# Filling products placed ahead of a recurrent mixer's key turning and first level scores; router logits in two column halves

### What is the reference?

```python
def chunk_gla(q, k, v, log_f, s0):                       # in chunks
    cum = jnp.cumsum(log_f, axis=3)
    diff = cum[:, :, :, :, None, :] - cum[:, :, :, None, :, :]
    decay = jnp.where(tri, jnp.exp(jnp.where(tri, diff, 0.0)), 0.0)
    scores = jnp.einsum('bhntd,bhnsd,bhntsd->bhnts', q, k, decay)
    o_intra = jnp.einsum('bhnts,bhnsv->bhntv', scores, v)
    q_in = q * jnp.exp(cum)
    k_out = k * jnp.exp(cum[:, :, :, -1:, :] - cum)
    kv = jnp.einsum('bhnsd,bhnsv->bhndv', k_out, v)
...
        xl = xl + g1l * (jnp.concatenate([a_lat, b_lat, c_lat], axis=-1) @ w_out[layer])
        h2l = (rms_norm(xl, norm2_gain[layer]) * (1.0 + sc2l) + sh2l).reshape(-1, D_MODEL)
...
def hierarchical_moe(h, w_rg, b_rg, w_re, b_re, w_gate, w_up, w_down):
    g_logits = h @ w_rg + b_rg                            # 4 groups
    e_logits = (h @ w_re + b_re)...                       # 4 x 8 experts: 36 logits in all
```

### Which lines change?

In the mixer's stage the share of the decays goes from 10 to 15 on the scale of 235, which puts all parts of the chain behind it 5 shares later against the projections; and the first two score products of the levels get the position 0.06 of their part in place of 0 and 0.0375. In the last projection the logits of even feature tiles go to PSUM partitions 0 to 36 and those of odd ones to 64 to 100; ScalarE copies one half out and VectorE the other; and in place of the transposes four products with a matrix of two identities one above the other add the halves as they turn them.

```diff
-        small = stack.enter_context(nc.sbuf_tensor("m_small", [P, n + 3 * N_LOGITS + 1 + 2 * TT], F32, side="right"))
+        small = stack.enter_context(nc.sbuf_tensor("m_small", [P, n + 4 * N_LOGITS + 2 + 2 * TT], F32, side="right"))
...
+        self.pairs = small[:, n:n + N_LOGITS + 1]
...
-    acc, raw, n_lg = K.rstd[:, 1], K.tmp[:N_LOGITS + 1, 0], N_LOGITS + 1
+    acc, raw, n_lg = K.rstd[:, 1], K.rstd[:, 0], N_LOGITS + 1
+    side = lambda x: slice(x * HD, x * HD + n_lg)
...
-            nc.tensor.matmul(K.psum[:n_lg, LOGITS], pre.gained[:, k], x[:, k], start=(k == 0), stop=False)
+            nc.tensor.matmul(K.psum[side(k % 2), LOGITS], pre.gained[:, k], x[:, k], start=(k < 2), stop=False)
         eng.wait_ge(sem["added"], KD - 2)
-        nc.tensor.matmul(K.psum[:n_lg, LOGITS], pre.last, acc, start=False, stop=False)
+        nc.tensor.matmul(K.psum[side(0), LOGITS], pre.last, acc, start=False, stop=True)
         eng.wait_ge(sem["squared"], KD)
-        nc.tensor.matmul(K.psum[:n_lg, LOGITS], pre.last, K.tmp[:, (KD - 1) % 2], start=False, stop=True).then_inc(sem["logits"], 1)
+        nc.tensor.matmul(K.psum[side(1), LOGITS], pre.last, K.tmp[:, (KD - 1) % 2], start=False, stop=True).then_inc(sem["logits"], 1)
         eng.wait_ge(sem["lifted"], 1)
+        eng.wait_ge(sem["lifted_too"], 1)
+        eng.wait_ge(sem["paired"], 2)
         for t in range(TT):
-            m = nc.tensor.transpose(K.psum[:, BACK, t * n_lg:(t + 1) * n_lg], raw[:, t * P:(t + 1) * P], K.ident[:n_lg, :n_lg])
+            m = nc.tensor.matmul(K.psum[:, BACK, t * n_lg:(t + 1) * n_lg], raw[:, t * P:(t + 1) * P], pre.pairs, start=True, stop=True)
...
+        nc.gpsimd.tensor_tensor(pre.pairs, K.ident[:, 0:n_lg], K.ident[:, HD:HD + n_lg], ALU.add).then_inc(sem["paired"], 1)
+        yield 0.9
+        eng.wait_ge(mixed, TT)
+        nc.gpsimd.memset(raw, 0.0).then_inc(sem["paired"], 1)
...
+        eng.wait_ge(sem["paired"], 2)
+        eng.wait_ge(sem["logits"], 1)
+        nc.vector.tensor_copy(raw[side(1)], K.psum[side(1), LOGITS]).then_inc(sem["lifted_too"], 1)
...
-        nc.scalar.activation(raw, K.psum[:n_lg, LOGITS], ACT.Copy).then_inc(sem["lifted"], 1)
+        nc.scalar.activation(raw[side(0)], K.psum[side(0), LOGITS], ACT.Copy).then_inc(sem["lifted"], 1)
...
     def tensor(eng, sem):                      # of the level scores
         for i in range(n_items):
             for m in range(2):
-                yield (i + 0.3 * m) / n_items
+                yield max(0.06, (i + 0.3 * m) / n_items)
...
         (74, hgrn_logs(nc, K, f, e, k, c, e_tot)),
-        (10, hgrn_decays(nc, K, q, k, c, e, q_in, e_tot)),
+        (15, hgrn_decays(nc, K, q, k, c, e, q_in, e_tot)),
```

More of the change, by code:

```diff
@@ L1634, in __init__ @@
         n += N_LOGITS + 1
+        self.pairs = small[:, n:n + N_LOGITS + 1]
+        n += N_LOGITS + 1
         self.rate, self.std = small[:, n:n + TT], small[:, n + TT:n + 2 * TT]
@@ L1723, in scalar @@
         nc.scalar.activation(pre.rate, pre.rate, ACT.Exp, scale=-0.5)
-    return Program(["loaded", "small", "zeroed", "gained", "shifted", "done", "taken", "squared", "added", "logits", "lifted", "back", "rooted"],
+    return Program(["loaded", "small", "zeroed", "gained", "shifted", "done", "taken", "squared", "added", "logits", "lifted", "lifted_too", "paired", "back", "rooted"],
                    sync=sync, gpsimd=gpsimd, tensor=tensor, vector=vector, scalar=scalar)
```

### What did one profiled run look like?

How to read it: one execution, slowest core, us unless ns; L and a number is a source line. 1 busy time by engine, 2 the same in 40 slices (tenths; PEclk the granted TensorE clock), 3 DMA queues, 4 the chain that set the end, 5 groups by cost and what they waited for, 6 DMA issues and landing times. The chain is left out here.

```text
span 2107.2 us, 32314 instructions
## 1 busy us (share of the span) xinstructions
PE 1958.1 (93%) x13230; PEld 1364.8 (65%) x13230; DVE 985.6 (47%) x1956; ACT 622.1 (30%) x1322; POOL 355.6 (17%) x304
## 2 busy tenths in 40 slices
PE   8999999988999999998998898897899999999997
PEld 5885767745666567686997664684785555445542
DVE  5772076724543325477636777738743221111103
ACT  4551163241223222442123255325223111111111
POOL 5442103202310323340002100201300000000001
PEclk9999999999999999998999998899889999999999
DMA  4222201200101972120113110000017999999997
GB/s 170 91 82 78 80 22 54 80 26 21 41 22 41 403 279 87 40 71 30 42 61 111 35 29 31 2 2 31 2 68 329 410 426 430 429 427 428 430 428 317
DMA packets 51682, 325.89 MB, mean 155 GB/s; under 512 B 6352, under 2 KB 9040, under 8 KB 33232
## 3 DMA queue, kind: packets, MB, share of 16 engines
q1 hardware_dynamic: 48224, 311.75, 37.4%
q10 hardware_dynamic: 2160, 7.87, 0.9%
q0 software_dynamic: 1152, 4.19, 0.5%
HBM read 311.73 MB, written 9.96 MB: 153 GB/s over the span
## 5 line engine op out<-in xcount | busy, mean ns | idle before, releaser
L4093 PE MATMUL psum<-m_ring,m_xg 128*64 128x512 f32 x944 | 207.2, 593 | 7.2 <-DMA m_ring<-in_w_in 7.2
L4093 PEld LDWEIGHTS psum<-m_ring,m_xg 128*64 128x64 f32 x944 | 68.4, 137 | 142.0 <-issue 141.9
L4075 PEld LDWEIGHTS psum<-m_sel,m_htok 128*128 128x128 f32 x1024 | 118.3, 194 | 13.7 <-issue 12.2
L4075 PE MATMUL psum<-m_sel,m_htok 128*128 128x128 f32 x1024 | 122.7, 279 | 1.4 <-DVE m_sel L4066 1.4
L4103 DVE TENSOR_TENSOR m_hid<-rstd,psum 64x512 f32<-64x512 f32 x32 | 22.1, 690 | 215.7 <-ACT rstd L4099 215.7
L4099 ACT ACTIVATE rstd<-psum 64x512 f32<-64x512 f32 x32 | 18.9, 589 | 300.5 <-PE psum L4093 300.5
L4118 PE MATMUL psum<-m_ring,level 128*64 128x512 f32 x432 | 98.0, 604 | 3.0 <-DMA m_ring<-in_w_down 2.3
L4181 POOL DMA_INDIRECT m_ring<-expert_rows,m_pos x8 | 7.7, 969 | 466.4 <-DMA expert_rows<-tmp 464.3
L289 PE MATMUL psum<-h,wring 128*128 128x256 f32 x336 | 82.3, 389 | 4.0 <-POOL n_v L262 2.0
L444 PE MATMUL psum<-wring,h 128*128 128x128 f32 x704 | 83.5, 277 | 0.7 <-ACT n_k L350 0.5
L832 PE MATMUL psum<-wring,h 128*128 128x512 f32 x192 | 82.6, 592 | 0.0
(11 more groups left out here) (774 smaller groups left out, 4133.9 us busy)
## 6 DMA issues: line engine op xcount, KB each, us to landing
m_ring<-in_w_in SPq DMA_DIRECT2D x59, 2048.0 KB, 25.3
m_ring<-in_w_down SPq DMA_DIRECT2D x54, 1024.0 KB, 27.8
wring<-in_w1f SPq DMA_DIRECT2D x60, 512.0 KB, 3.5
ada_ring<-in_w_ada SPq DMA_DIRECT2D x12, 2048.0 KB, 12.6
wring<-in_w2f SPq DMA_DIRECT2D x31, 512.0 KB, 3.5
x<-in_w_in SPq DMA_DIRECT2D x5, 2048.0 KB, 22.1
x<-in_w_down SPq DMA_DIRECT2D x10, 1024.0 KB, 28.9
expert_rows<-tmp ACTq DMA_DIRECT2D x15, 512.0 KB, 10.0
```

Source lines behind the costliest of these rows:

```text
L4075: m = nc.tensor.matmul(K.psum[:, GATHER + k // 4, at:at + n], h_tok[:, t, k * P:(k + 1) * P], W.sel[:, t].rearrange("p s n -> p (s n)")[:, ...
L4093: m = nc.tensor.matmul(K.psum[i * SLOTS:(i + 1) * SLOTS, UP + s], W.xg[:, k, s], w[i], start=(k == 0), stop=(k == KD - 1))
```

### How long did it take before?

| what | value |
|---|---|
| median of 3 runs | 2108.89 us (2107.81 to 2112.14) |
| profiled execution, its own time | 2109.18 us |
| span of the profile | 2107.2 us |
| TensorE busy | 1958.1 us (93%) |
| VectorE busy | 985.6 us (47%) |
| granted TensorE clock, mean | 0.966 |

### Did it help?

New time over old: 0.9921, so faster.

The changed kernel takes 2091.01 us (median of 6 runs, 2085.31 to 2096.32) against 2108.35 us for the kernel before (6 runs, 2105.6 to 2113.23). The ratio is 0.9921 with a 95% interval of 0.9903 to 0.9939: 17.3 us less by the medians, 13 to 20 us by the interval. The two profiled executions differ by 20.2 us (spans 2107.2 and 2087.0 us).

The account below looks back on a forecast made before the run. The prediction took TensorE to bound the kernel in the mixer's stage. From 2108.9 us it took 9 us for that stage (idleness and clock) and 3.5 us for the logits: about 2096.5 us, range 2090 to 2104.

Parts of the forecast that it names:

- Idleness: Mixer's stage, TensorE's waits before the key turning (4.0 us) and first level scores (4.6 us): some 7 of 8.6 us go.
- The clock: Mixer's stage, around TensorE's two waits: about 4.4 us lost to missing granted clock, perhaps 2.5 us of it won back.
- The two shifts: Mixer's stage, filler moved ahead: five shares of 235 stand for about 4.2 us, the position 0.06 for about 3.0 us.
- The stage's end moves by all of it: Mixer's stage: 12.67 us of filler stood behind the chain, so the stage's end should move by the whole about 9 us.
- The way to a slower kernel: Mixer's stage end: VectorE delays the chain beyond 12.67 us of filler, TensorE waits some 7 us more, about 2113 us; slower: 0.03.
- The logits: Last projection: twenty instructions at 0.22 us save 4.2 us, turning gives back about 0.4; the end comes about 3.5 us earlier.
- Later stages: Stages behind the mixer's: they just start earlier; no size of their own was given.

### Why was the prediction right, and which sizes it missed?

**The main cause.** The kernel became faster because TensorE no longer stands still in front of the key turning and the first level scores. It waited 4.0 and 4.65 us there, and behind both waits ran at a lower clock. With the two edits of the mixer alone the stage fell from 253.94 to 240.05 us and the kernel from 2108.83 to 2093.45 us, ratio 0.9936 (0.9917 to 0.9955).

**The number.** The prediction named 2096.5 us with a range down to 2090; 2091.01 us lies 1 us inside it. It forecast 12.4 us less and 17.3 were measured (13 to 20), so the path was right and the size too small.

**Idleness.** The prediction took some 7 of 8.6 us of waits away. The waits between 940 and 1000 us sum to 10.4 us before (4.0, 4.6, 1.3, 0.5) and to 2.8 us after (1.2, 1.2, 0.4): 7.6 us. A wait of 1.0 us for VectorE came in later. Over the whole stage the idle time fell from 16.3 to 9.5 us, by 6.9 us. Right.

**The clock: too small.** The prediction reckoned 4.4 us lost to the low clock and 2.5 us won back. The granted clock from 955 to 980 us was 0.73 before and 1.00 after, so all of it came back. With products nobody reads put into the two waits, in the old order, the clock was 1.00 too and the stage was 5.59 us shorter. Four groups of instructions behind the waits ran in 7.86 us in place of 12.79. Among them, 16 score instructions took 1.16 against 2.08 us; from 974 to 979 us the granted clock was 1.00 against 0.50, that is 2.4 GHz against 1.2. This term is 4.9 us where 2.5 was put down. The Trainium skill, "TensorE: Matmul & The Clock Gate", Part 1, "What's actually happening", says that the throttled state is the default and activity lifts it. The run with unread products agrees: 0.73 without them, 1.00 with them.

**The two shifts: sized by length, which is not how they act.** The prediction gave 5 shares of 235 about 4.2 us of filler and the position 0.06 about 3.0 us. It took them from "197 us of projections", which is the sum of the projections' shares (113 and 84) and not a measured time. And positions only decide between whole groups of products, of 1.7 and 3.5 us. Two groups of 16 instructions, 6.9 us by their starts, came to stand directly ahead of the turning. With the 5 shares alone, and the scores at their old position, the stage took 245.89 us, and 16 score instructions still came after a wait of 4.96 us. The position put two groups of 1.8 and 1.9 us ahead of them and brought 5.84 us more, wait and clock together.

**"The stage's end moves by all of it".** Right: 7.31 us of filling products were left behind the chain after the change, 12.67 before. The way to a slower kernel, a chain that ends later than its filler, did not come about. What the prediction left out is a condition for the gain: with both edits in TensorE's order only, a filling product waited 5.19 us for ScalarE to empty its bank, and the stage took 246.61 us (some 1.7 of them near 910 us, see below, which the changed kernel's 239.98 us do not have). The change gets its full gain because the same shares also move the copies on ScalarE and VectorE.

**The logits.** The prediction had 4.2 us less for products and 0.4 more for turning, about 3.5 us. The 16 products took 3.63 us in place of 7.06, and from the first of them to the end of the four behind them it was 4.3 us less. The turning took 1.05 us in place of 0.43, and the wait ahead of it 0.91 in place of 0.68. The whole took 7.29 us in place of 10.73: 3.44 us less. The Trainium skill, "TensorE: Matmul & The Clock Gate", under "Why this matters for your kernels", says that small products whose outputs lie in separate column groups run concurrently. The trace agrees: half the time for the same 16 instructions, and the two products behind them, one to each half, start at 1583.80 and 1583.81 us. The gain was not given back: with this part alone the expert layer took 499.38 us, before 499.42.

**Later stages.** They "just start earlier" is true of their programs and not of one pair of profiles. From the end of the mixer's stage to the logits the traces show 495.35 us before and 492.47 after, but 498.77 with the logits alone and 485.36 with the 5 shares more and nothing else, in all of which this stretch has the same instructions. Part of the 20.2 us between the profiles is thus scatter. The same seems to hold for 1.7 us near 910 us, where two groups of products ran slowly in the kernel before and fast after, ahead of anything the change moves. Without the two, 20.2 is 20.2 - 2.9 - 1.7 = 15.6 us: about 12.2 in the mixer's stage and 3.4 in the logits. The prediction had 9 and 3.5; most of the difference is clock. (The stage's 1600 instructions took 7.1 us less, 5.4 without the 1.7 near 910 us. Of these 5.4 us, 4.9 are the four groups above; the last 0.5 us was not placed.)

### What carries over to other kernels?

Price a wait of TensorE by its length and by what the products behind it lose to the clock: here 8.6 us of waits cost 4.9 us more. When filling products are moved ahead of a wait, look where the copies that empty their banks stand on the other engines, or the filler takes over the wait: here 5.19 us. Where the order is made from positions, read the order that results in whole groups rather than the length of the shift.

### What did the runs show that was not expected?

- Work that nobody reads, put into two waits, made the kernel faster: 2099.89 against 2108.83 us (ratio 0.9963, 0.9948 to 0.9979), 8.9 us, more than the 3.44 us that the two column halves save in the logits.
- The clock's answer to one and the same wait is not the same in each run. Behind a wait of 1.77 to 1.98 us for GpSimd near 910 us, two groups of 8 instructions from the same place in the order took 5.6 us in four kernels and 3.9 us in the other four. Waits of 1.86, 1.89, 1.90 and 1.98 us were followed by the slow form, 1.77, 1.83, 1.89 and 1.93 us by the fast one. From 909 to 915 us the granted clock was 0.72 in the kernel before and 1.00 in the changed one. What decides between them stays open. The order of the instructions is the same up to there, but the three kernels with the old share of 10 were all slow and of the five with 15 one was, so with one profile of each, an effect of the change is not excluded. The same is seen behind the wait for the first scores: after 4.96 us in both, the group behind the scores took 2.54 us with the 15 shares in TensorE's order alone and 3.70 us with them on all engines. Rows near 910 us with the logits' part alone (slow) and with the 15 shares on all engines and nothing else (fast):

```profile
910.12 2.43 PE L289 MATMUL psum<-h,wring 128*128 128x256 f32 x8 [1.89 <-POOL n_v L262]
912.34 3.19 PE L289 MATMUL psum<-h_ig,n_v 128*128 128x256 f32 x8
```

```profile
909.78 1.99 PE L289 MATMUL psum<-h,wring 128*128 128x256 f32 x8 [1.89 <-POOL n_v L262]
911.61 1.89 PE L289 MATMUL psum<-h_ig,n_v 128*128 128x256 f32 x8
```

- One stretch of unchanged instructions, between the mixer's stage and the logits, took from 485.36 to 498.77 us over the profiles. In its two long stages, from 1272 us on in the shortest case and from 1281 in the longest, the granted clock was 0.90 and 0.90 in the shortest and 0.85 and 0.86 in the longest.
